# Turning the first group of probabilities in the middle of a half projection, and copying it out behind the next step's exponentials

## The chip, the core and the metric

The kernel runs on one core of a Trainium2 chip. The metric is the device time of one launch in microseconds, as the median of timed runs. Five engines work in parallel, each through its own queue in order: TensorE (PE, matmuls and transposes), VectorE (DVE), ScalarE (ACT), GpSimd (POOL) and SyncE (SP, here only DMA). They wait for each other by semaphores (`wait_ge`, `then_inc`).

## The reference

Two layers over a sequence of 1024 positions with 1024 features, float32. Each layer adds a mixer and a gated feed-forward part to `h`:

```
def hybrid_mixer(h, pos, w_in, ...):
    proj = h @ w_in                       # h is the normed input
    aq, ak, av, bq, bk, bv, cb, cc, ch = jnp.split(proj, SPLITS, axis=-1)
    # A: 4 heads of 64, rotary on q and k, mixture of three dilated causal windows
    o_a = dilated_mixture_attention(aq, ak, av)
    # B: 4 heads, each with two causal softmaxes over the same v of 128
    o_b = (softmax(q1 k1) - lam * softmax(q2 k2)) v, then rms_norm
    # C: 256 channels of a gated convolution over 3 positions
    o_c = cb * causal_dwconv(cc * ch, conv_w)
    return jnp.concatenate([o_a, o_b, o_c], axis=-1) @ w_out
```

The change lies in the attention of A and B and in the projections `h @ w_in` that run beside it.

## The kernel before

Features lie on the 128 partitions, positions along the free axis. All matrix products of the projections are done in three passes (`three_pass`, L813 to L816): high part by high part, low part of the data, low part of the weights, each 128x128 by 128x512. A half projection (`project_half`, L818) makes 128 features for 512 positions: 8 row blocks (`KT` = 8) x 3 passes = 24 matmuls into one bank of the accumulation memory.

Attention is done in six units of 128 features (`ATTENDING` = 6): units 0 and 1 are dilated (two heads of 64 each, `j` = 0, 1, whose probabilities are turned and attended separately), units 2 to 5 are plain (two softmaxes of one head, mixed into one matrix of probabilities). Unit 5 is `FINAL`. Each unit runs over eight steps `i` (`QB` = 8) of 128 queries against `(i + 1) * 128` keys. `g` counts steps over everything.

A step has these parts:

- TensorE: `scores` of the next step; `attend_group` of a group left over from the step before; `turn_group` of the first group (transposes of up to four 128x128 blocks of probabilities into the single bank `TURNED`, L1101); one half projection for a later unit (not in `FINAL`, where rows of the output projection stand in its place); then the remaining groups: `turn_group` of group `m + 1` ahead of `attend_group` of group `m` (L1114). In steps 4 to 7 a plain unit has two groups and a dilated one four; below that one and two.
- VectorE: `tops` (L1760): scores plus mask into `prob`, with the row maximum, as soon as the scores of the next step are there; `shares` (L1768 to L1777): reciprocals, and in plain units the mixing of the two softmaxes into `prob` (`prob_ready`); then the evacuation of the half projection (L1628). After the evacuation of step 1, it rotates Q of the unit that is being projected (`rotate`, L1715: L1718, L1720, L1721, L1723), after that of step 3 it rotates K.
- ScalarE: `keep_turned` (L1405): copies a turned group out of `TURNED` into one of two buffers (`turned_out`); `exps` (L1459): the two exponentials of the next step, each after its `tops`; `keep_head`. At step 6 `keep_q`, at step 7 `cross_k` (two copies of K for the next unit, L1452, L1453).
- GpSimd splits each weight tile into high and low part when the slot is free; SyncE loads the tiles.

`turn_group` waits for the probabilities (`exp_done` or `prob_ready`) and for the bank (`turned_out` of the group before). `attend_group` waits for `turned_out` of its own group. `project_half(n, t, b, between)` already takes a dictionary of things to issue ahead of row block `k`. `exps(g + 1, i + 1)` waits for `top_done` of step `g + 1`. ScalarE's queue before:

```
g, many = step_of(layer, u, i), len(groups(i, dilated))
keep_turned(g, i, dilated, 0)
if i == 0:
    keep_v()
if i < QB - 1:
    exps(g + 1, i + 1)
...
for n in range(1, many):
    keep_turned(g, i, dilated, n)
```

Of the kernel before, what the change touches and what calls it, by code (L numbers as in the profile page):

```python
# [18 lines left out]
KT = D_MODEL // P  # L19
# [100 lines left out]
FINAL = ATTENDING - 1  # L120
# [106 lines left out]
def build(nc, x_t, positions, stream, vectors, first_g, rope, identity, causal, dilation, out_t):  # L227
# [7 lines left out]
    with ctx:  # L235
# [84 lines left out]
        def bank(b, n=1):  # L320
            return ps[:, b:b + n, :].rearrange("p b t -> p (b t)")
# [3 lines left out]
        PROJ, SCORE, TURNED, HEAD = 0, 2, 6, 7  # L325
# [14 lines left out]
        def groups(i, dilated):  # L340
            return [(j, b, min(4, i + 1 - b)) for j in ((1, 0) if dilated else (0,)) for b in range(0, i + 1, 4)]
# [5 lines left out]
        def turning_step(u):  # L347


            return 1 if u == FINAL else 0  # L350
# [105 lines left out]
        def step_of(layer, u, i):  # L456
            return (layer * ATTENDING + u) * QB + i
# [6 lines left out]
        def plain_steps(layer, u, i):  # L464

            return (layer * B_UNITS + u - A_UNITS) * QB + i + 1
# [314 lines left out]
        def _(pe):  # L781
# [4 lines left out]
            def next_tile():  # L786

                n = tile[0]
                tile[0] += 1
                return n  # L790
# [4 lines left out]
            def ready(n):  # L795
                pe.wait_ge(w_ready, n + 1)
                return slot_of(n)
# [6 lines left out]
            def take_bank(b):  # L804
                if b in held:
                    pe.wait_ge(evac_done, held[b] + 1)

            def half_ends(b, instruction):
                instruction.then_inc(half_done, 1)
                held[b] = half[0]  # L810
                half[0] += 1

            def three_pass(out, s, w, hi, lo, start, stop):  # L813
                pe.matmul(out, w_hi[:, s, w], hi, start=start, stop=False)  # L814
                pe.matmul(out, w_hi[:, s, w], lo, start=False, stop=False)  # L815
                return pe.matmul(out, w_lo[:, s, w], hi, start=False, stop=stop)  # L816

            def project_half(n, t, b, between={}):  # L818

                s = ready(n)  # L820
                take_bank(b)
                for k in range(KT):
                    if k in between:
                        between[k]()
                    ended = three_pass(bank(b), s, slice(k * P, (k + 1) * P), x_hi[:, k, halves_of_t[t]],
                                       x_lo[:, k, halves_of_t[t]], k == 0, k == KT - 1)
                half_ends(b, ended)

            def out_rows(n, t, b, units, start, stop, between={}):

                s = slot_of(n)
                for u in units:
                    if u in between:
                        between[u]()
                    hi, lo = mixed[u]
                    ended = three_pass(bank(b), s, slice(u * P, (u + 1) * P), hi[:, halves_of_t[t]],
                                       lo[:, halves_of_t[t]], start and u == units[0], stop and u == units[-1])
                return ended
# [253 lines left out]
            def turn_group(g, i, dilated, layer, u, n):  # L1092
                j, b0, blocks = groups(i, dilated)[n]
                if dilated:
                    pe.wait_ge(exp_done, 2 * g + 2 - j)
                else:
                    pe.wait_ge(prob_ready, plain_steps(layer, u, i))
                if turned[0]:
                    pe.wait_ge(turned_out, turned[0])
                for b in range(blocks):  # L1100
                    ended = pe.transpose(ps[:, TURNED, b * P:(b + 1) * P], prob[:, g % 2, j, (b0 + b) * P:(b0 + b + 1) * P],  # L1101
                                         eye[:, :])
                ended.then_inc(turned_done, 1)
                turned[0] += 1
# [29 lines left out]
            def attention(layer):  # L1134
# [9 lines left out]
                n = next_tile()  # L1144
# [4 lines left out]
                for u in range(ATTENDING):  # L1149
                    dilated = u < A_UNITS  # L1150
                    for i in range(QB):
                        g, todo = step_of(layer, u, i), groups(i, dilated)
# [13 lines left out]
                        if u == FINAL and i == 0:  # L1166
                            n = next_tile()
# [4 lines left out]
                        if u == FINAL and i == 1:  # L1172
# [5 lines left out]
                            out_rows(n, 1, PROJ + 1, MIX_ORDER[:3], True, False)  # L1178
                            pe.wait_ge(mix_by_pool, layer * len(SPLIT_BY_POOL) + 4)
                            out_rows(n, 0, PROJ, MIX_ORDER[3:4], False, False)  # L1180
                        turn_group(g, i, dilated, layer, u, 0)
                        if i == 0:

                            pe.wait_ge(evac_done, first_half + PROJECTED_V[u])
# [1 line left out]
                        if u < FINAL:  # L1186
                            if i % 2 == 0:
                                n = next_tile()
                            project_half(n, i % 2, PROJ + i % 2)
                        elif i == 2:  # L1190
                            pe.wait_ge(mix_by_pool, len(SPLIT_BY_POOL) * (layer + 1))
                            pe.wait_ge(mix_lo_done, layer + 1)
                            out_rows(n, 0, PROJ, MIX_ORDER[4:-1], False, False)
                            pe.wait_ge(penultimate_lo, 2 * (layer + 1))
                            half_ends(PROJ, out_rows(n, 0, PROJ, MIX_ORDER[-1:], False, True))
                            half_ends(PROJ + 1, out_rows(n, 1, PROJ + 1, MIX_ORDER[3:], False, True))
                        elif i > 2:
                            t = (i + 1) % 2
                            if t == 0:
                                n = next_tile()  # L1200
                                ready(n)
                            take_bank(PROJ + t)
                            if i < QB - 1:
                                half_ends(PROJ + t, out_rows(n, t, PROJ + t, MIX_ORDER, True, True))
                            else:

                                out_rows(n, t, PROJ + t, MIX_ORDER, True, False)
# [82 lines left out]
        def _(act):  # L1290
# [114 lines left out]
            def keep_turned(g, i, dilated, n):  # L1405
                size = groups(i, dilated)[n][2] * P
                act.wait_ge(turned_done, turned[0] + 1)
                act.activation(turned_groups[turned[0] % 2][:, 0:size], ps[:, TURNED, 0:size], ACT.Copy)\
                   .then_inc(turned_out, 1)
                turned[0] += 1  # L1410
# [44 lines left out]
            def exps(g, i):  # L1455
                for j in (1, 0):
                    act.wait_ge(top_done, 2 * g + 2 - j)
                    scores = prob[:, g % 2, j, 0:(i + 1) * P]
                    act.activation(scores, scores, ACT.Exp, bias=neg_top[:, g % 2, j:j + 1], scale=-1.0,  # L1459
                                   accum_out=total[:, g % 2, j:j + 1]).then_inc(exp_done, 1)  # L1460
# [29 lines left out]
            def attention(layer):  # L1490
                attended = layer * ATTENDING
                keep_first(layer)
                exps(step_of(layer, 0, 0), 0)
                for u in range(ATTENDING):
                    dilated = u < A_UNITS
                    for i in range(QB):
                        g, many = step_of(layer, u, i), len(groups(i, dilated))
                        keep_turned(g, i, dilated, 0)
                        if i == 0:
                            keep_v()  # L1500
                        if i < QB - 1:
                            exps(g + 1, i + 1)
                        if u == 0 and i == 0:
                            keep_q(attended, halves_of_t[1])
                            cross_k(attended, halves_of_t[1])
                        if u < FINAL and i == QB - 2:
                            keep_q(attended + u + 1)
                        if u < FINAL and i == QB - 1:
                            cross_k(attended + u + 1)
                        if u and i == turning_step(u):  # L1510
                            keep_mix(layer, u - 1)
                        if u == FINAL and i == 0:
                            split_second_channel(layer)
                            scale_heads(layer)
                        for n in range(1, many):
                            keep_turned(g, i, dilated, n)
                            if u < FINAL and i == QB - 1 and n == max(1, many - 2):
                                exps(g + 1, 0)
                        keep_head(g, i, u)
                keep_mix(layer, FINAL)  # L1520
# [793 lines left out]
```

## Time and profile before

| What | Value |
|---|---|
| median of 3 timed runs | 2505.93 us (2505.64 to 2508.2) |
| the profiled execution, own time | 2507.96 us |
| its span, first to last instruction | 2506.2 us |
| TensorE busy | 2414.8 us, 96% |
| VectorE busy | 1500.1 us, 60% |
| ScalarE busy | 889.0 us, 35% |
| GpSimd busy | 1199.1 us, 48% |
| mean granted TensorE clock | 0.991 |

The profile comes from one execution. Its span is 1.8 us shorter than the time of that same execution; start and end outside the engines make the rest. Busy shares are averages over attention, output projection and feed-forward, which have different limits.

### The profile page before, as it was taken

To read this page: it belongs to the slowest core of one execution; us is meant where nothing else is said; L and a number is where in the kernel's file an instruction comes from. 1 tells how busy PE (TensorE), PEld (TensorE's weight loads), DVE (VectorE), ACT (ScalarE), POOL (GpSimd) and SP (SyncE) were. 2 spreads that over 40 slices of the span, in tenths; PEclk is the share of its full clock that TensorE was granted. 3 is DMA by queue.
4 is the path that set the end of the run, shared out by engine and by line. 5 is a ranking of instruction groups with operands and counts; after the bars stand their busy time and mean duration, and the time that the engine had idled before them with its cause. 6 is when DMAs were issued, how large, how long until landed. Compare 5 with 4: busy or idle time off the path is not lost.

```text
span 2506.2 us, 31227 instructions
## 1 busy us (share of the span) xinstructions
PE 2414.8 (96%) x11564; PEld 2003.7 (80%) x11564; DVE 1500.1 (60%) x2160; ACT 889.0 (35%) x1708; POOL 1199.1 (48%) x787
## 2 busy tenths in 40 slices
PE   7999999998999999999999999989989999999998
PEld 6888888777788888888778888878778888888886
DVE  8654677547555555555685566783575555555555
ACT  4344444424332233332423344452342222222333
POOL 3211122447666666666421211241686666666665
PEclk9999999999999999999999999999999999999999
DMA  4010011221111111111220010121211111111111
GB/s 146 27 30 27 30 34 43 90 65 34 51 51 51 51 51 62 56 51 54 102 76 26 26 34 26 34 74 39 59 56 62 51 51 51 51 51 51 51 51 67
DMA packets 55750, 131.35 MB, mean 52 GB/s; under 512 B 4784, under 2 KB 24368, under 8 KB 55600
## 3 DMA queue, kind: packets, MB, share of 16 engines
q1 hardware_dynamic: 54016, 128.07, 15.5%
q8 instruction: 93, 1.52, 0.2%
q10 hardware_dynamic: 1584, 1.28, 0.2%
q14 instruction: 57, 0.47, 0.1%
HBM read 119.64 MB, written 9.44 MB: 52 GB/s over the span
## 4 chain that ended last, share of the span: by engine, by line
PE 71%; DVE 19%; ACT 4%; issue 2%; POOL 2%; DMA 1%; DVEq 0%; POOLq 0%; SPq 0%; ACTq 0%
PE ps L843 14%; PE ps L844 13%; PE ps L845 13%; PE ps L814 7%; PE ps L816 7%; PE ps L815 7%; DVE k_next L2069 4%; PE ps L1114 4%; PE ps L1101 3%; DVE h L1720 1%; PE ps L1088 1%; PE ps L1089 1%; DVE k_next L2076 1%; DVE q_next L1690 1%; DVE padded L2041 1%
## 5 line engine op out<-in xcount | busy, mean ns | idle before, releaser
L594 POOL CAST w_hi<-stage 128x1024 fp32r<-128x1024 f32 x68 | 73.5, 1081 | 791.8 <-PE ps L816 732.2
L629 POOL TENSOR_TENSOR w_lo<-more_stage,w_hi 128x512 fp32r<-128x512 f32 x204 | 297.5, 1458 | 214.5 <-ACT w_hi L1534 196.0
L814 PE MATMUL ps<-x_hi,w_hi 128*128 128x512 f32 x928 | 375.8, 405 | 5.6 <-DVE q_next L1628 4.6
L629 POOL TENSOR_TENSOR w_lo<-stage,w_hi 128x512 fp32r<-128x512 f32 x186 | 268.9, 1446 | 202.2 <-ACT w_hi L1534 184.8
L816 PE MATMUL ps<-x_hi,w_lo 128*128 128x512 f32 x928 | 365.4, 394 | 0.0
L815 PE MATMUL ps<-x_lo,w_hi 128*128 128x512 f32 x928 | 364.5, 393 | 0.0
L1648 DVE TENSOR_TENSOR h<-ps,h 128x1024 f32<-128x1024 f32 x160 | 194.1, 1223 | 192.2 <-PE ps L845 189.3
L843 PE MATMUL ps<-mix,w_hi 128*128 128x512 f32 x708 | 279.7, 395 | 10.2 <-DVE h L1648 7.5
L843 PE MATMUL ps<-T_hi,w_hi 128*128 128x512 f32 x688 | 270.6, 393 | 9.6 <-DVE q_next L2041 8.0
L844 PE MATMUL ps<-mix,w_hi 128*128 128x512 f32 x708 | 276.4, 390 | 0.0
L845 PE MATMUL ps<-mix,w_lo 128*128 128x512 f32 x708 | 276.4, 390 | 0.0
L844 PE MATMUL ps<-T_lo,w_hi 128*128 128x512 f32 x688 | 269.7, 392 | 0.0
L845 PE MATMUL ps<-T_hi,w_lo 128*128 128x512 f32 x688 | 269.6, 392 | 0.0
L843 PE MATMUL ps<-B_hi,w_hi 128*128 128x512 f32 x552 | 216.5, 392 | 2.9 <-ACT padded L1326 1.1
L845 PE MATMUL ps<-B_hi,w_lo 128*128 128x512 f32 x552 | 214.9, 389 | 0.0
L844 PE MATMUL ps<-B_lo,w_hi 128*128 128x512 f32 x552 | 214.8, 389 | 0.0
L1534 ACT ACTIVATE w_hi<-more_stage 128x512 fp32r<-128x512 f32 x188 | 113.7, 626 | 281.1 <-PE ps L845 139.2
L814 PEld LDWEIGHTS ps<-x_hi,w_hi 128*128 128x128 f32 x928 | 176.2, 190 | 42.1 <-issue 6.5
L816 PEld LDWEIGHTS ps<-x_hi,w_lo 128*128 128x128 f32 x928 | 176.0, 190 | 38.7
L815 PEld LDWEIGHTS ps<-x_lo,w_hi 128*128 128x128 f32 x928 | 176.5, 190 | 35.7 <-issue 1.2
L1534 ACT ACTIVATE w_hi<-stage 128x512 fp32r<-128x512 f32 x180 | 109.1, 627 | 269.0 <-PE ps L845 134.6
L1459 ACT ACTIVATE prob<-prob,neg_top 128x128 f32<-128x128 f32 (+3 forms) x192 | 147.3, 772 | 127.6 <-DVE neg_top L1760 127.2
(241 smaller groups left out, 4639.3 us busy)
## 6 DMA issues: line engine op xcount, KB each, us to landing
stage<-stream SPq DMA_DIRECT2D x112, 512.0 KB, 3.7
more_stage<-stream SPq DMA_DIRECT2D x68, 512.0 KB, 4.3
h<-x_t SPq DMA_DIRECT2D x16, 512.0 KB, 6.8
stage<-stream SPq DMA_DIRECT2D x18, 448.0 KB, 4.7
saved_h<-h SPq DMA_DIRECT2D x8, 512.0 KB, 6.0
h<-saved_h SPq DMA_DIRECT2D x8, 512.0 KB, 3.3
out_t<-h SPq DMA_DIRECT2D x16, 256.0 KB, 2.1
stage<-stream SPq DMA_DIRECT2D x18, 64.0 KB, 4.9
```

Source lines behind the costliest of these rows:

```text
L629: pool.tensor_tensor(block_of(w_lo, n), raw, block_of(w_hi, n).bitcast(f32), ALU.subtract)\
L814: pe.matmul(out, w_hi[:, s, w], hi, start=start, stop=False)
L815: pe.matmul(out, w_hi[:, s, w], lo, start=False, stop=False)
L816: return pe.matmul(out, w_lo[:, s, w], hi, start=False, stop=stop)
L843: pe.matmul(out, block_of(w_hi, n)[:, columns], hi, start=start, stop=False)
L844: pe.matmul(out, block_of(w_hi, n)[:, columns], lo, start=False, stop=False)
L845: return pe.matmul(out, block_of(w_lo, n)[:, columns], hi, start=False, stop=stop)
L1114: ended = pe.matmul(ps[:, HEAD, at:at + wide], turned_groups[count % 2][:, (b - b0) * P:(b - b0 + 1) * P], v_cur[:, b, dims], start=b == 0 ...
L1459: act.activation(scores, scores, ACT.Exp, bias=neg_top[:, g % 2, j:j + 1], scale=-1.0, accum_out=total[:, g % 2, j:j + 1]).then_inc(exp_do ...
L1534: act.activation(block_of(w_hi, at), raw_block(layer, n), ACT.Copy).then_inc(block_hi, 1)
L1648: dve.tensor_tensor(h[:, m, :], bank(DOWN + 2 * (m % 2), 2), h[:, m, :], ALU.add)\
L2069: dve.scalar_tensor_tensor(k_next[:, :], padded[:, PAD - back:PAD - back + SEQ], tap, k_next[:, :], ALU.mult, ALU.add).then_inc(dve_seq, 1)
```

## The change

In every step but a unit's first, and in every unit but the last, the first group is turned ahead of row block 4 of the half projection instead of ahead of the projection. ScalarE copies that group out behind the exponentials of the next step instead of ahead of them. In step 0 of each unit and in the whole of unit `FINAL` the order is as before.

```diff
@@ TensorE, attention @@
-                        turn_group(g, i, dilated, layer, u, 0)
+
+                        def turn():
+                            turn_group(g, i, dilated, layer, u, 0)
+
+                        if i == 0 or u == FINAL:
+                            turn()
                         if i == 0:
...
                             if i % 2 == 0:
                                 n = next_tile()
-                            project_half(n, i % 2, PROJ + i % 2)
+                            project_half(n, i % 2, PROJ + i % 2, {KT // 2: turn} if i else {})
@@ ScalarE, attention @@
-                        keep_turned(g, i, dilated, 0)
+                        if i == 0 or u == FINAL:
+                            keep_turned(g, i, dilated, 0)
                         if i == 0:
                             keep_v()
                         if i < QB - 1:
                             exps(g + 1, i + 1)
+                        if i and u < FINAL:
+                            keep_turned(g, i, dilated, 0)
                         if u == 0 and i == 0:
```

## Rows read from the trace of the kernel before

**Rows 1.** The page: engines' busy time, and the chain that ended last by engine.
```profile
PE 2414.8 (96%) x11564; PEld 2003.7 (80%) x11564; DVE 1500.1 (60%) x2160; ACT 889.0 (35%) x1708; POOL 1199.1 (48%) x787
...
PE 71%; DVE 19%; ACT 4%; issue 2%; POOL 2%; DMA 1%; DVEq 0%; POOLq 0%; SPq 0%; ACTq 0%
```

**Rows 2.** Waits of TensorE: us in total, times, longest.
```profile
PE ps L1101 <- DVE prob L1777: 24.1, 20, 3.8
```

**Rows 3.** Timeline, layer 0, plain unit 3, steps 2 and 3: start, duration, engine, line.
```profile
316.36 0.49 ACT L1408 ACTIVATE padded<-ps 128x384 f32<-128x384 f32 x1 [0.54 <-PE ps L1101]
316.76 2.61 DVE L1720 TENSOR_TENSOR h<-h,sin_t 128x1024 f32<-128x1024 f32 x1
...
320.54 1.23 DVE L1723 TENSOR_TENSOR q_next<-q_next,h 128x1024 f32<-128x1024 f32 x1
...
321.66 0.83 PE L1114 MATMUL ps<-v_cur,padded 128*128 128x128 f32 x6
...
323.75 0.19 ACT L1459 ACTIVATION_READ_ACCUMULATOR prob<-prob,neg_top 128x1 f32 x1
323.84 0.35 ACT L1472 ACTIVATE heads<-ps,total_share 128x128 f32<-128x128 f32 x1
...
325.23 0.66 PE L1101 MATMUL ps<-eye,prob 128*128 128x128 f32 x4 [1.15 <-DVE prob L1777]
```

**Rows 4.** Timeline, layer 0, plain unit 3, steps 4 and 5.
```profile
334.11 0.60 ACT L1408 ACTIVATE padded<-ps 128x512 f32<-128x512 f32 x1 [1.13 <-PE ps L1101]
...
339.40 0.27 PE L1101 MATMUL ps<-eye,prob 128*128 128x128 f32 x1
...
341.24 0.26 ACT L1408 ACTIVATE padded<-ps 128x128 f32<-128x128 f32 x1
...
342.90 0.66 PE L1101 MATMUL ps<-eye,prob 128*128 128x128 f32 x4 [0.48 <-DVE prob L1777]
```

**Rows 5.** Timeline, layer 0, dilated unit 1, steps 2 and 4.
```profile
173.03 0.49 PE L1101 MATMUL ps<-eye,prob 128*128 128x128 f32 x3
...
174.58 0.47 ACT L1408 ACTIVATE padded<-ps 128x384 f32<-128x384 f32 x1
...
191.40 0.27 PE L1101 MATMUL ps<-eye,prob 128*128 128x128 f32 x1
...
191.96 0.25 ACT L1408 ACTIVATE padded<-ps 128x128 f32<-128x128 f32 x1
...
193.02 0.60 ACT L1408 ACTIVATE padded<-ps 128x512 f32<-128x512 f32 x1 [0.81 <-PE ps L1101]
...
193.77 0.30 PE L1101 MATMUL ps<-eye,prob 128*128 128x128 f32 x1 [0.61 <-ACT padded L1408]
```

**Rows 6.** Timeline, layer 0, plain unit 3, step 7.
```profile
360.10 0.60 PE L1101 MATMUL ps<-eye,prob 128*128 128x128 f32 x4
360.45 0.47 PE L814 MATMUL ps<-x_hi,w_hi 128*128 128x512 f32 x1
...
362.61 1.06 ACT L1453 ACTIVATE k_twice<-k_next 64x1024 fp32r<-64x1024 f32 x1
...
366.02 0.22 PE L1088 MATMUL ps<-k_twice,q_split 128*128 128x128 f32 x1
```

**Rows 7.** Timeline of TensorE: three instructions with more than 2 us idle ahead.
```profile
45.87 1.05 PE L988 MATMUL ps<-ones,q_next 128*128 128x1 f32 x8 [2.43 <-DVE q_next L1690]
...
77.75 0.47 PE L814 MATMUL ps<-x_hi,w_hi 128*128 128x512 f32 x1 [2.05 <-DVE q_next L1628]
...
1311.36 0.77 PE L814 MATMUL ps<-x_hi,w_hi 128*128 128x512 f32 x1 [2.57 <-DVE q_next L1628]
```

**Rows 8.** Stretches of 5 us: span, busy by engine, granted clock, DMA share, GB/s.
```profile
45.00:50.00 5.00, 3.24 (x17) 2.50 (x17) 4.55 (x19) 0.00 (x0) 0.00 (x0) 1.00 0.05 19
75.00:80.00 5.00, 2.95 (x14) 2.34 (x13) 4.58 (x14) 0.92 (x4) 0.00 (x0) 0.91 0.00 0
80.00:85.00 5.00, 5.00 (x18) 3.89 (x18) 0.48 (x3) 1.18 (x4) 0.00 (x0) 0.74 0.00 0
1310.00:1315.00 5.00, 3.64 (x9) 2.99 (x10) 2.78 (x8) 1.31 (x4) 0.00 (x0) 0.66 0.01 3
```

## The prediction

> **What bounds the kernel now.** I read the page first. TensorE is busy for 96% of the span and holds 71% of the chain that ended last, VectorE 19%, ScalarE 4% [rows 1]. So TensorE sets the time wherever it runs without a break, and a change that gives it no less work can gain only from its waits. The list of who waited for whom comes next, since it gives the upper bound of a gain: TensorE waits for the mixed probabilities (L1777) ahead of a turn 20 times, 24.1 us [rows 2]. The timeline places these 20. Twelve lie where the change acts, in each of the units 2 to 4 of both layers: one of 1.15 us at step 3 [rows 3] and one of about 0.48 us at step 5 [rows 4], 6 x 1.63 = 9.8 us. The other eight (24.1 - 9.8 = 14.3 us) lie at a unit's step 0 or in the last unit, where the order stays. Within the stretch that the diff touches, no more than 9.8 us can be gained.
>
> Why those twelve waits exist matters more. In step 1 of a unit, VectorE takes out the second half of Q and then rotates it, 1024 columns in four operations; in step 3 it does the same for K. The table multiplication alone takes 2.61 us, and the last operation ends at 321.77 [rows 3]. VectorE's queue runs in order, so the row maxima of the next step (`tops`) stand behind the rotation, and ScalarE's exponentials behind them. In rows 3 TensorE ends the half projection of step 2 and starts to attend at 321.66, while ScalarE is through with the exponentials of step 3 only about 323.84, where its next instruction starts. Today that lateness shows only as the 1.15 us wait in step 3, because the copy that step 2 itself needs (L1408, 316.36) had been made before the exponentials.
>
> **The change part by part.** No work goes or comes: the same transposes and copies, and no DMA moves. Two orders change in 70 steps (5 units x 7 steps x 2 layers). GpSimd's and SyncE's queues are not passed, and GpSimd's weight splits are released by the ends of half projections as before.
>
> (a) TensorE: the first group is turned after four of the eight row blocks of the projection. The probabilities are there by then in every step (they were late by 1.15 us at most, four row blocks take about 2.7 us), so the 9.8 us of waits go. Gain 9.8.
>
> (b) ScalarE: `keep_turned` of the first group stands behind `exps(g + 1, i + 1)`. Queued behind it on ScalarE are the Q or K copies, the other groups and `keep_head`; who waits for it is TensorE, which needs this copy for `attend_group` of the first group, and already for the next turn where there are more groups (one bank). The question for each step is whether exponentials and copy end before the projection does. I put this against the timeline for all 70 steps:
> - Steps 1, 3, 5 and 6: the exponentials end 1.3 to 4.9 us before the projection, less the copy of at most 0.60. Hidden; the tightest is step 1 of unit 4, where a convolution on VectorE comes first, still with 0.9 us to spare.
> - Step 2, behind the rotation of Q, plain unit: ScalarE is free at 323.84, the copy takes 0.49 (that of 316.36), and from the end of a copy to the TensorE instruction that waited for it is 0.15 us (193.02 + 0.60 to 193.77) [rows 3, 5]. TensorE goes on at 324.48 instead of 321.66: 2.82 us.
> - Step 4, behind the rotation of K, plain: 341.24 + 0.60 + 0.15 = 341.99 against 339.40 [rows 4]: 2.59 us.
> - The same in dilated units: step 2, 174.58 + 0.49 + 0.15 = 175.22 against 173.03, 2.19 us; step 4, 191.96 + 0.60 + 0.15 = 192.71 against 191.40, 1.31 us [rows 5].
>
> Both ends of this chain hang on TensorE's own projection end two halves earlier, so a stall does not shorten the next one. There are six plain and four dilated units: 6 x (2.82 + 2.59) + 4 x (2.19 + 1.31) = 32.5 + 14.0 = 46.5 us. Losses.
>
> (c) Step 7 has no exponentials in that place, but the copy now waits for the turn in the middle and `cross_k` stands behind it. The projection would start at 360.10, where the turn starts now. The copy starts 2.72 us (12 matmuls, half of the 24 that run from 360.45 to 366.02) plus 0.60 of the turn later, at about 363.45, and ends 0.60 later; two K copies of 1.06 end at 366.2, plus 0.15 against 366.02 [rows 6]: 0.3 us. It counts in the four dilated units; in the plain ones the next unit's step 0 has a wait of about 0.9 us or more at its turn that takes it in. 1.2 us; bounds 0 and 10 x 0.3.
>
> (d) In step 1 of unit 0 the projection waits for its bank (77.75 and 1311.36) [rows 7]. The turn ran ahead of this wait and now runs after it: 2 x 0.35 = 0.7 us.
>
> Sum of the waits: 46.5 + 1.2 + 0.7 - 9.8 = +38.6 us.
>
> (e) TensorE's clock. This is the cost that before shows only at other places, so I bound it. Long idle stretches of TensorE of a size like 2.2 to 2.8 us: 2.05 us before 77.75 and 2.57 us before 1311.36, and after both the granted clock is at the lower level (1.2 of 2.4 GHz) for a while; 2.43 us before 45.87, and there it stays at 1.00 [rows 7, 8]. Adding up what is missing from 1.00: 5 x (0.09 + 0.26) = 1.75 and 5 x 0.34 = 1.7 us of work lost for each fall. Twelve waits of 2.59 or 2.82 and four of 2.19 make 16; the four of 1.31 I leave out, since none of the twelve of 1.15 and 0.48 had a fall. Lower bound 0, upper bound 16 x 1.7 = 27 us; I take the two thirds that rows 7 show, 11 falls, 18.7 us.
>
> The Trainium skill (TensorE: Matmul & The Clock Gate, Why this matters for your kernels) advises to leave no idle gap above about 3 us between bursts of matmuls. By that, none of the new waits would lower the clock and the sum would end at (d). The gaps of 2.05 and 2.57 us here did cost clock, so I go by the rows.
>
> Total: 38.6 + 18.7 = +57.3 us. The profiled execution took 2507.96 us with a span of 2506.2 (1.8 us around it, which does not change), so 2565.3 on its own basis; the three timed runs have a median of 2505.93, 2.0 below it, so 2563 us. About 0.2% (5 us) is what a measurement of this kernel can tell from no change.
>
> **Rivals.**
> - R1, the waits come but the clock holds. For it: the 2.43 us gap without a fall. Against it: the two with one. 2505.93 + 38.6 = 2544.5.
> - R2, all 16 waits or more bring a fall, or a fall lasts longer (two gaps of some 3.8 us had their probabilities late too, in the last unit): 38.6 + 27 = 2571.5, and above 2576 if several last twice as long.
> - R3, the rotations get quicker. The 2.61 us for the table multiplication is 1.4 us more than that of its neighbour operations of 1.2, and GpSimd splits weights at that time. If the shifted order parted them, each of the 20 waits would be 1.4 shorter or gone: 46.5 - 16 x 1.4 - 4 x 1.31 = 18.9 instead of 46.5, no falls, total 18.9 + 1.2 + 0.7 - 9.8 = +11, 2517. Against it: GpSimd's split and the rotation are both released by the end of the same projection, also after the change.
> - R4, other side, faster: exponentials end in time, the copy is hidden everywhere, and only the waits of (a) go: 2505.93 - 9.8 = 2496. It decides at the point where ScalarE is free 2.8 us earlier in step 2 and 2.6 earlier in step 4. Nothing in the diff moves the rotation, so the rows speak against it.
> - R5, no change beyond the measurement: waits of (b) only about 10 us in sum. This takes half a microsecond for each instead of 2.3.
>
> **How the numbers follow.** Forecast with 4 to 16 falls, up to two of them of double length (2551 to 2576): 0.66. R1, with 0 to 3 falls and the sum of the waits up to 3 us lower (2541 to 2551): 0.14. R2's upper part (above 2576): 0.08. R3 and partial forms of it (2511 to 2541): 0.07. R5: 0.02. R4: 0.03. The range 2541 to 2576 holds 0.80. Slower 0.66 + 0.14 + 0.08 + 0.07 = 0.95, same 0.02, faster 0.03.
>
> **What the changed kernel's profile would show.** (a) right: the wait of L1101 for L1777 falls from 24.1 to about 14.3 us with 8 entries. (b) right: new waits of TensorE for the copy L1408 of about 46 us in 20 entries, at steps 2 and 4 of the first five units, 2.6 to 2.8 us in plain and 2.2 and 1.3 us in dilated ones, ahead of `attend_group` or a turn directly behind the projection. (c) right: scores of the next unit 0.3 us late at step 7. (e) right: about 11 stretches with the clock at the lower level that before does not have. The prediction is wrong if ScalarE's exponentials for the next step end before the half projection in steps 2 and 4, or if the clock falls in clearly fewer or more places.

## The result and the profile after

The changed kernel takes 2562.0 us (median of 4 runs, 2560.7 to 2564.42) against 2505.78 us before: a ratio of 1.0222, 95% interval 1.0206 to 1.0238. The change makes the kernel 56 us slower. The forecast was 2563 us.

The profiled execution took 2560.7 us with a span of 2558.9, 52.7 us more than the span before. Its page has the same instructions as before, with TensorE busy 20.6 us longer; TensorE's share of the chain is the same as in [rows 1], and VectorE gives one point to ScalarE:

```profile
PE 2435.4 (95%) x11564; PEld 2011.6 (79%) x11564; DVE 1501.0 (59%) x2160; ACT 892.3 (35%) x1708; POOL 1199.9 (47%) x787
...
PE 71%; DVE 18%; ACT 5%; POOL 3%; issue 3%; DMA 1%; DVEq 0%; SPq 0%; POOLq 0%; ACTq 0%
```

The waits of TensorE (us in total, times, longest; line numbers have moved: L1413 is the copy L1408, L1785 the mixing L1777, L1768 the maxima L1760, L1728 the table multiplication L1720):

```profile
PE ps L1101 <- ACT padded L1413: 30.8, 26, 2.4
PE ps L1114 <- ACT padded L1413: 16.4, 8, 2.6
PE ps L1101 <- DVE prob L1785: 12.4, 8, 3.8
```

The wait for the mixed probabilities fell from 24.1 us in 20 entries [rows 2] to 12.4 in 8. In its place TensorE waits 47 us for ScalarE's copy, where it waited 4.6 + 0.6 us before. The same place as [rows 3], plain unit 3 of layer 0, step 2 (timeline; start, duration, engine, line):

```profile
338.06 1.23 DVE L1731 TENSOR_TENSOR q_next<-q_next,h 128x1024 f32<-128x1024 f32 x1
339.20 0.68 DVE L1768 CUSTOM_DVE_ANT_0 prob<-ps,causal_mask 128x512 f32<-128x512 f32 x1
...
339.93 0.72 ACT L1464 ACTIVATE prob<-prob,neg_top 128x512 f32<-128x512 f32 x1 [6.59 <-DVE neg_top L1768]
...
341.26 0.19 ACT L1464 ACTIVATION_READ_ACCUMULATOR prob<-prob,neg_top 128x1 f32 x1
341.35 0.47 ACT L1413 ACTIVATE padded<-ps 128x384 f32<-128x384 f32 x1
341.96 0.91 PE L1114 MATMUL ps<-v_cur,padded 128*128 128x128 f32 x6 [2.63 <-ACT padded L1413]
```

To be read from the top: the rotation ends, the maxima follow, ScalarE stands 6.59 us for them with a copy behind it that could have been made 4.8 us before (the turn in the middle ends at 336.58, the copy starts at 341.35), then makes the exponentials and only then the copy, and TensorE has stood idle for 2.63 us. Step 4 of the same unit answers to [rows 4]:

```profile
359.99 0.19 ACT L1464 ACTIVATION_READ_ACCUMULATOR prob<-prob,neg_top 128x1 f32 x1
360.08 0.57 ACT L1413 ACTIVATE padded<-ps 128x512 f32<-128x512 f32 x1
...
360.80 0.30 PE L1101 MATMUL ps<-eye,prob 128*128 128x128 f32 x1 [2.40 <-ACT padded L1413]
```

Dilated units wait 1.93 us at step 2 and 1.02 at step 4, in place of none in [rows 5]. All 20 new waits lie in steps 2 and 4 of the first five units. The granted clock (5 us stretches; span, busy by engine, clock, DMA share, GB/s) falls after some of them and not after others; [rows 8] had this only elsewhere:

```profile
265.00:270.00 5.00, 4.43 (x18) 3.94 (x19) 3.24 (x7) 2.07 (x7) 0.00 (x0) 0.66 0.00 0
285.00:290.00 5.00, 3.95 (x16) 3.66 (x17) 2.51 (x5) 1.18 (x4) 0.00 (x0) 0.66 0.00 0
340.00:345.00 5.00, 3.04 (x19) 2.73 (x19) 3.59 (x9) 3.02 (x9) 0.00 (x0) 1.00 0.00 0
360.00:365.00 5.00, 4.20 (x17) 3.84 (x18) 3.05 (x6) 0.94 (x4) 0.00 (x0) 0.66 0.00 0
```

Ten such falls are new, five in each layer: after all six waits of 2.4 us in step 4 of the plain units, after two of six of 2.63 us and two of four of 1.93 us. Added up over the stretches, each of the ten is 1.7 us of missing clock. Other falls, in the kernel before too (behind its wait of 3.82 us at 455.62), are 3.4 us, twice as much.

### The profile page after: what moved, and what is told of

It reads as the page before. It is cut to its first block, busy times and chain, and to the rows that moved or that the text cites. A ratio compares the mean times of both kernels' runs of the same rounds, so it can differ in the third digit from the quotient of the medians.

```text
span 2558.9 us, 31227 instructions
## 1 busy us (share of the span) xinstructions
PE 2435.4 (95%) x11564; PEld 2011.6 (79%) x11564; DVE 1501.0 (59%) x2160; ACT 892.3 (35%) x1708; POOL 1199.9 (47%) x787
## 3 DMA queue, kind: packets, MB, share of 16 engines
q10 hardware_dynamic: 1584, 1.28, 0.2%
## 4 chain that ended last, share of the span: by engine, by line
PE 71%; DVE 18%; ACT 5%; POOL 3%; issue 3%; DMA 1%; DVEq 0%; SPq 0%; POOLq 0%; ACTq 0%
PE ps L843 14%; PE ps L845 14%; PE ps L844 14%; PE ps L814 6%; PE ps L816 6%; PE ps L815 6%; PE ps L1114 4%; DVE k_next L2077 3%; PE ps L1101 2%; DVE h L1728 2%; PE ps L1088 2%; PE ps L1089 2%; ACT prob L1464 2%; DVE h L1726 1%; DVE q_next L1698 1%
## 5 line engine op out<-in xcount | busy, mean ns | idle before, releaser
L814 PE MATMUL ps<-x_hi,w_hi 128*128 128x512 f32 x928 | 381.0, 411 | 6.0 <-DVE q_next L1636 5.1
```

## The experiments

Each kernel was timed beside the kernel before on the same chip. The median of the kernel before lay between 2505.8 and 2508.7 us from one group of runs to the next, so that kernels of different groups are better compared by their ratios. All edits are against the changed kernel unless said otherwise.

| Kernel | median us | ratio to before (95%) |
|---|---|---|
| changed kernel | 2562.0 | 1.0222 (1.0206 to 1.0238) |
| turn only | 2540.8 | 1.0128 (1.0113 to 1.0143) |
| copy only | 2566.3 | 1.0234 (1.0218 to 1.0249) |
| copy early in steps 2 and 4 | 2502.0 | 0.9977 (0.9968 to 0.9987) |
| waits filled | 2547.7 | 1.0157 (1.0142 to 1.0172) |
| only steps 2 and 4 changed | 2565.3 | 1.0221 (1.0206 to 1.0236) |
| rotation behind the maxima | 2499.9 | 0.9964 (0.9950 to 0.9978) |
| late turn in 3 and 5 only | 2496.3 | 0.9956 (0.9944 to 0.9969) |
| the same and step 0 | 2493.3 | 0.9942 (0.9929 to 0.9956) |
| before, rotation behind the maxima | 2493.3 | 0.9946 (0.9932 to 0.9959) |
| the last two together | 2490.8 | 0.9932 (0.9919 to 0.9944) |

### Which half of the change costs

Turn only: ScalarE's queue as before.

```diff
-                        if i == 0 or u == FINAL:
-                            keep_turned(g, i, dilated, 0)
+                        keep_turned(g, i, dilated, 0)
...
-                        if i and u < FINAL:
-                            keep_turned(g, i, dilated, 0)
```

> Only TensorE's half of the change: the first group is turned in the middle of the projection, ScalarE copies it out ahead of the next exponentials, as before the change. Theory T (the loss comes from the copy standing behind late exponentials in steps 2 and 4): no wait of 2 us and more at these steps, no additional fall of the clock. The waits for the probabilities (11.7 us of the changed kernel's gain) go, a turn in the middle costs 0.07 us in each of 70 steps (5 us), and step 7 is late by 0.4 (4 us, half of it taken in). But the exponentials of the odd steps now wait for the middle of the projection, VectorE takes the half of step 3 out 1.5 to 2 us later and rotates K later, and the group left over from step 4 is copied out behind these exponentials: 6 x 1.3 us. Sum about +3, 2509 us. Rival M (the turn in the middle breaks the run of matmuls and is itself the loss): stays near the changed kernel, 2550 us or more.

It took 2540.8 us, 32 more than I expected; both theories missed. The waits at steps 2 and 4 are gone as T says, but ten others came, at step 6, with this timeline in dilated unit 1 of layer 0:

```profile
218.47 0.60 PE L1101 MATMUL ps<-eye,prob 128*128 128x128 f32 x4
...
219.10 0.60 ACT L1413 ACTIVATE padded<-ps 128x512 f32<-128x512 f32 x1 [2.74 <-PE ps L1101]
...
219.60 1.14 ACT L1464 ACTIVATE prob<-prob,neg_top 128x1024 f32<-128x1024 f32 x1
...
222.93 1.05 ACT L1453 ACTIVATE q_split<-q_next 64x1024 fp32r<-64x1024 f32 x1
...
224.01 0.49 ACT L1413 ACTIVATE padded<-ps 128x384 f32<-128x384 f32 x1
...
224.64 0.63 PE L1101 MATMUL ps<-eye,prob 128*128 128x128 f32 x4 [1.66 <-ACT padded L1413]
```

ScalarE idles 2.74 us for the turn in the middle, then makes two exponentials and two Q copies, and the second group's copy (224.01) stands behind all four. The cause is the same as in the changed kernel, a copy behind other work in an in-order queue, in a place that I had not costed. TensorE waits 10.9 + 10.9 us for the copy, against 4.6 + 0.6 us before. The mean clock is 0.983 against 0.991. Six falls came with it, behind all six of these ten waits that are 1.66 us or longer; the four behind 1.66 us in the dilated units are of the long kind, so the six are some 17 us of missing clock.

Copy only: TensorE's order as before.

```diff
-                        if i == 0 or u == FINAL:
-                            turn()
+                        turn()
...
-                            project_half(n, i % 2, PROJ + i % 2, {KT // 2: turn} if i else {})
+                            project_half(n, i % 2, PROJ + i % 2, {})
```

> Only ScalarE's half of the change: the turn stays ahead of the projection, the copy of the first group goes behind the next exponentials. T: the same waits at steps 2 and 4 and the same sort of clock falls as in the changed kernel, without the 0.07 us of each turn in the middle (5 us) and without the late step 7 (2 to 3 us): about 2554 us. Rival M: the loss goes with the turn, about 2506 us.

It took 2566.3 us: rival M is refuted, since ScalarE's half alone costs as much as the whole change. The 33 us that the turn alone costs are another loss, by waits at step 6 that the changed kernel does not have. The waits here are those of the changed kernel:

```profile
PE ps L1101 <- ACT padded L1412: 31.6, 26, 2.4
PE ps L1114 <- ACT padded L1412: 16.4, 8, 2.7
```

It was 12 us above my number. Its mean clock is 0.979 against 0.985; over the span that is 2567.4 x 0.021 - 2558.9 x 0.015 = 15.5 us more of missing clock, so more and longer falls of the clock at the same waits make up the difference. Behind the 20 waits there are 13 falls instead of ten, five of them of the long kind, and two of the 13 stand behind waits of 1.12 and 1.13 us (117.44 and 1465.56).

### Which steps

The order of ScalarE as before in steps 2 and 4 alone:

```diff
-                        if i == 0 or u == FINAL:
+                        if i in (0, 2, 4) or u == FINAL:
                             keep_turned(g, i, dilated, 0)
...
-                        if i and u < FINAL:
+                        if i not in (0, 2, 4) and u < FINAL:
                             keep_turned(g, i, dilated, 0)
```

> The changed kernel, but in steps 2 and 4 of each unit ScalarE copies the first group out ahead of the next exponentials, as before the change; all else as changed. T: all of the new waits of 1.9 to 2.6 us and all ten new clock falls go (42 + 16 us), what stays is the gain of 11.7 us from the probabilities, the 5 us of the turns in the middle and 2 us at step 7: 2501 us, and 2500 to 2504. A rival by which each of the 70 copies behind the exponentials costs something: 70 - 20 = 50 of them left, 5/7 of the loss, 2545 us.

2502.0 us: 20 of the 70 steps carry all of the loss, and the rest of the change is a small gain. The waits show it:

```profile
PE ps L1101 <- DVE prob L1785: 12.4, 8, 3.9
...
PE ps L1101 <- ACT padded L1413: 4.6, 12, 0.6
```

The complement, both halves of the change in steps 2 and 4 only:

```diff
-                        if i == 0 or u == FINAL:
+                        if not (i in (2, 4) and u < FINAL):
                             turn()
...
-                            project_half(n, i % 2, PROJ + i % 2, {KT // 2: turn} if i else {})
+                            project_half(n, i % 2, PROJ + i % 2, {KT // 2: turn} if i in (2, 4) and u < FINAL else {})
...
-                        if i == 0 or u == FINAL:
+                        if not (i in (2, 4) and u < FINAL):
                             keep_turned(g, i, dilated, 0)
...
-                        if i and u < FINAL:
+                        if i in (2, 4) and u < FINAL:
                             keep_turned(g, i, dilated, 0)
```

> The kernel before, with both halves of the change only in steps 2 and 4 of the first five units (20 of 70 steps), the complement of the run that left ScalarE's order there alone. T: the waits of 42 us come, with 8 to 14 clock falls of 1.6 us, and since TensorE is late by then the twelve waits for the probabilities in steps 3 and 5 go all the same (9.8 us); 20 turns in the middle cost 1.4 us: 2506 + 42 + 18 - 10 + 1 = 2557 us, 2552 to 2564. Rival (the loss is spread over the 70 steps): 2506 + 2/7 of 56 = 2522 us.

2565.3 us, as much as the whole change; the waits for the copy are 30.7 and 16.4 us. It is 8 us above my number, and has 13 falls behind the 20 waits, three more than the changed kernel, of which three are of the long kind: as much as 16 short ones, where my number had 11. Two of the 13 stand behind waits of 1.00 us in step 4 of dilated unit 1 (202.01 and 1461.84); behind the first the clock reads 0.95 (200 to 205) and 0.71 (205 to 210). Such waits I had left out of the sum.

### Why the exponentials are late

VectorE's rotation behind the maxima of the next step, the copy still behind the exponentials:

```diff
                             tops(layer, u, i + 1)
+                            if u < FINAL and i in (2, 4):
+                                rotate(q_next if i == 2 else k_next)
...
-                        if u < FINAL and i == 1:
-                            rotate(q_next)
-                        if u < FINAL and i == 3:
-                            rotate(k_next)
```

> The changed kernel, and on VectorE the rotation of Q and of K moved behind the row maxima of the next step (rotation at step 2 behind the maxima for step 3, and at step 4 behind those for step 5), so that the exponentials come early in steps 2 and 4 too. T (the copy is late only because the exponentials stand behind maxima that stand behind a rotation): the waits of 1.9 to 2.6 us for the copy and the ten clock falls go although the copy still stands behind the exponentials: about 2502 us, as the run with the copy early in 2 and 4. The mixing for steps 3 and 5 ends as late as now, but the turn in the middle covers it. Rival (the place behind the exponentials costs by itself): 2545 us or more. Rival (the lateness moves on to the mixing and to the taking out of the halves): 2515 to 2530 us.

2499.9 us: with the copy still behind the exponentials, the waits for it at steps 2 and 4 are gone (4.6 and 0.6 us are left, as before the change), once the exponentials in front of it are in time. This is the chain of the prediction shown by its other end. The timeline of unit 3, step 2, also shows something that I did not look for:

```profile
317.60 0.69 DVE L1768 CUSTOM_DVE_ANT_0 prob<-ps,causal_mask 128x512 f32<-128x512 f32 x1 [0.33 <-PE ps L1089]
...
318.83 1.38 DVE L1726 STREAM_SHUFFLE h<-q_next 128x1024 f32<-128x1024 f32 x1
...
319.06 0.71 ACT L1464 ACTIVATE prob<-prob,neg_top 128x512 f32<-128x512 f32 x1
...
320.25 1.23 DVE L1728 TENSOR_TENSOR h<-h,sin_t 128x1024 f32<-128x1024 f32 x1
```

The table multiplication takes 1.23 us instead of 2.61 [rows 3].

### The clock by itself

Work that nobody reads, put into the waits, so that they end at the same time but TensorE is busy in them:

```diff
+                            if i in (2, 4):
+                                take_bank(PROJ + 1)
+                                for k in range(4 if dilated and i == 4 else 8):
+                                    pe.matmul(bank(PROJ + 1), w_hi[:, slot_of(n), k * P:(k + 1) * P],
+                                              x_hi[:, k, halves_of_t[0]], start=True, stop=True)
```

> The changed kernel with idle work added: behind the half projections of steps 2 and 4 TensorE makes 8 extra matmuls of 128x512 (4 in step 4 of the dilated units) into the other projection bank, which nothing reads; 0.227 us each, 1.8 us (0.9 us), less than the wait that follows. T with the clock as a cost of its own: the waits keep their end, idle time shrinks to under 1 us, the granted clock stays at 1.00 there, and the ten falls of 1.6 us go: 2562 - 16 = 2546 us. If the falls cost nothing of their own (they only lie where time is lost anyway): 2562 us, no change. If extra work prolongs the step: above 2562 us, up to 2562 + 20 x 1.7 = 2596.

2547.7 us with 144 matmuls more: 14 us faster than the changed kernel. In plain unit 3 the waits of steps 2 and 4 end 18.84 us apart in the changed kernel (341.96 and 360.80) and 18.85 us in this one (336.36 and 355.21), so the added work did not move their ends. The stretches with the ends of these waits and those behind them read 1.00. For step 4 of unit 3, where the changed kernel has a fall from 361 on:

```profile
355.00:360.00 5.00, 4.79 (x28) 4.30 (x29) 3.77 (x7) 2.04 (x8) 0.00 (x0) 1.00 0.00 0
360.00:365.00 5.00, 5.00 (x30) 4.23 (x29) 2.23 (x4) 2.04 (x5) 0.63 (x1) 1.00 0.02 3
```

None of the ten falls is left (the mean clock is 0.991, as before the change). So of the 56 us some 14 are the clock, a cost of its own on top of the waits; by the ratios (1.0222 less 1.0157) it is 16 us, with an uncertainty of about 5.

### What the change is worth without its harm

The change only where the wait for the probabilities is, in steps 3 and 5 of plain units, everything else as before. The same four lines are edited, with another condition:

```diff
-                        if i == 0 or u == FINAL:
+                        if not (i in (3, 5) and not dilated and u < FINAL):
...
-                        if i and u < FINAL:
+                        if i in (3, 5) and not dilated and u < FINAL:
```

> The kernel before, with both halves of the change only in steps 3 and 5 of the plain units 2 to 4 (12 of 70 steps), where the turn waits for its probabilities and the next exponentials end 1.6 to 2.3 us ahead of the projection's end. T: the twelve waits (9.8 us) go, 12 turns in the middle cost 0.07 each (1 us), no new waits, no clock falls: 2505.8 - 9 = 2497 us. Rival: VectorE's lateness is only passed on to the next rotation, and the gain is given back at step 4 or later in the unit: 2505 us. Rival M: slower than 2506.

2496.3 us, as T says: the twelve waits are gone (14.3 us in 8 entries are left) and nothing is given back later. And with step 0 of units 3 and 4 added:

```diff
+        def late_turn(u, i):
+            return A_UNITS <= u < FINAL and (i in (3, 5) or i == 0 and u > A_UNITS)
```

> As the one before, and also in step 0 of the plain units 3 and 4 (4 more steps), where the turn waits 0.91 and 1.55 us for its probabilities. T: another 2 x (0.91 + 1.55) - 4 x 0.07 = 4.6 us: 2492.5 us. Rival: what follows in step 0 (the unit's V and the turned heads of the last unit share ScalarE) takes the gain back: as the one before, 2497 us.

2493.3 us, as T says, although its interval overlaps with that of the kernel without step 0; that the step counts is shown by the waits. The trace still has four of TensorE's waits for the mixing, all in places that were not touched:

```profile
PE ps L1104 <- DVE prob L1788: 9.4, 4, 3.8
```

Last, the shorter multiplication seen above. The kernel before, with nothing but the rotation moved (the diff above, with `before` as its base):

> The kernel before with nothing of the change, only VectorE's rotations moved behind the next step's maxima (steps 2 and 4). In the run that had this on top of the change, the table multiplication took 1.23 us instead of 2.6 there, since it no longer met GpSimd's weight split. If it is so here, the mixing for step 3 ends about 1.4 us earlier less 0.5 to 1 us that the rotation now waits for the scores, and the waits of 1.15 us at step 3 shrink to about 0.5 while those of 0.48 at step 5 go: 2505.8 - 6 = 2500 us. If the rotation starts later by as much as it gets shorter: no change, 2506 us.

2493.3 us, more than twice the gain that I expected. By the starts of the scores each plain unit is 0.30 (step 2), 1.31 (step 3) and 0.69 us (step 5) shorter, 6 x 2.3 = 13.8 us in all; the wait view, with 1.15 and 0.48 us, shows less of it, as its idle time begins at a modelled end. All twelve waits in steps 3 and 5 are gone without any late turn (14.3 us in 8 entries are left), and the view of the table multiplication (count, min/median/max in ns) tells why. First the kernel before, then this one:

```profile
L1720 DVE TENSOR_TENSOR h<-h,sin_t x28: 693/2580/2618, 50.7 to 1637.7; 128x1024 f32<-128x1024 f32 x20, 128x512 f32<-128x512 f32 x8
```

```profile
L1720 DVE TENSOR_TENSOR h<-h,sin_t x28: 691/1226/2489, 50.6 to 1626.2; 128x1024 f32<-128x1024 f32 x20, 128x512 f32<-128x512 f32 x8
```

Both together:

> The kernel with the late turn in steps 3 and 5 of the plain units and in step 0 of units 3 and 4 (2493 us), and the rotations moved as in the run before this one. The late turns already cover the waits that the move could shorten, so nothing is left to gain: 2493 us, within 2 us. If VectorE's earlier end also shortens the waits in step 0 that remain: 2490 us.

2490.8 us, 0.7% below the kernel before and the fastest of all. The intervals of the last two overlap with that of the step-0 kernel, so that the last 2.5 us are not certain. The wait for the mixing is still 9.4 us in 4 entries, as in the step-0 kernel, so the shorter waits of step 0 that the second expectation names did not come. The moved rotation also changes what the late turn is worth. Alone it gives 2493.3 us; with the whole change on top of it, 2499.9 us (0.9946 and 0.9964, in different groups and with overlapping intervals). Once the exponentials and the mixing are in time, the whole change has next to nothing left to gain.

## Why the prediction was right

Going by the starts of a step's scores in both timelines, the delay of the changed kernel grows in unit 3 of layer 0 from 17.52 us (step 2) to 20.10, 18.84, 21.64 and 22.35 (steps 3 to 6): +2.58, -1.26, +2.80, +0.71. The last two hold a fall of the clock. The 1 us between forecast and median is closer than the steps are, and partly luck: on the profiled execution the forecast is 2565.3 us against 2560.7, 4.6 us too much, and 3.3 us of that are made up for because the kernel before was profiled 2.0 us above its median and the changed one 1.3 us below.

- (a) Right in kind, a little larger. The twelve waits are gone; step 0 of units 3 to 5 lost 0.4, 0.2 and 0.4 us more of its wait, which is how the late step 7 is taken in.
- (b) Right in place, number and size. 20 waits at the steps named: 2.63, 2.41, 1.93 and 1.0 us in the wait view against 2.82, 2.59, 2.19 and 1.31 forecast, 42 us against 46.5. That view counts from the modelled end of the last matmul; going by the starts of scores the dilated steps lose 2.2 and 1.28 us, as forecast. In a plain unit, waits less the gain of (a) come to 2.58 - 1.26 + 1.97 = 3.3 us against 3.8 (1.97 is 2.61 - 0.64 for steps 4 and 5 of unit 3 in the kernel with filled waits, where no fall lies in them). Together 6 x 3.3 + 4 x 3.5 = 34 us against 36.7. The two experiments on steps 2 and 4 and the one on the rotation show the chain.
- (c) Right in kind; 0.37 us in plain and 0.5 in dilated units against 0.3. Half of the 24 matmuls from 360.45 to 366.02 is 2.79 us and not 2.72, which makes 0.07 us of the difference. Step 7 of unit 3, to be read beside [rows 6]: the scores start right behind the second K copy.

```profile
385.87 0.60 ACT L1413 ACTIVATE padded<-ps 128x512 f32<-128x512 f32 x1 [2.48 <-PE ps L1101]
...
387.59 1.06 ACT L1458 ACTIVATE k_twice<-k_next 64x1024 fp32r<-64x1024 f32 x1
...
388.74 0.30 PE L1088 MATMUL ps<-k_twice,q_split 128*128 128x128 f32 x1 [0.15 <-issue]
```

  Net of what step 0 takes in, 2.4 us against 1.2.
- (d) Forecast 0.7; the table of starts shows +0.14 and +0.23 at the two places, 0.4.
- (e) 10 falls against 11. What one costs: two units that differ only in a fall at step 2 differ by 2.85 + 0.10 - (2.58 - 1.26) = 1.6 us; at step 4 it is 2.80 + 0.71 - 1.97 = 1.54 us (1.7 forecast). In sum 16 us against 18.7, and the filled waits measured 14 to 16. The number of falls was luck in part. The two thirds came from three idle stretches; the kernel before has three more of such a length, of 1.92, 1.94 and 2.71 us (541.21, 1773.71, 2488.59), and only the last had a fall, so with them it is half, or 8 falls. And two kernels with the same 20 waits had 13 falls each. Where I was too narrow: I left out waits of 1.3 us, but the kernel before has a fall behind one of 1.38 us (33.82), and the experiments had falls behind waits of 1.66, 1.13, 1.12 and 1.00 us.
- Not foreseen: a turn in the middle costs 0.07 to 0.1 us for itself, seen in the steps without waits (1, 6, and 3 and 5 of dilated units), some 2 us there. And unit 5 gave 2.8 us back at its wait of 3.8 us: behind it the kernel before has a long fall in layer 0 and a short one in layer 1, the changed kernel a short one and none.

On the profiled execution this sums to 34 + 16 + 2.4 + 0.4 + 2 - 2.8 = 52 us against 52.7 measured. The timed runs of the changed kernel have a mean clock of 0.983 to 0.985 and differ by up to 3.7 us, with the lowest clock in the longest; their median lies 1.3 us above the profiled one. The page's advice on gaps in the Trainium skill (TensorE: Matmul & The Clock Gate, Why this matters for your kernels), by which none of these waits would have cost clock, is not borne out here: ten waits of 1.93 to 2.63 us did, and one of 3.79 us did not.

Of the rivals, R1 (the clock holds) falls with the ten stretches at the lower level, R4 and R5 with the 20 waits. R2 did not happen in the changed kernel, with ten falls and none of them long, but its two halves, more falls and longer ones, came in the copy-only kernel and in the one with only steps 2 and 4 changed. R3 did not happen in the changed kernel (2.58 us for the multiplication, as before), for the reason given: the split and the rotation start together. But its mechanism is real, as the moved rotation shows.

## What to carry to other kernels

In an in-order queue, an instruction whose input is ready should not be placed behind one that waits for a longer chain; before moving it, put for every step the end of the work in front of it beside the moment at which its reader wants it, as one backlog (here a rotation) in one step out of four is enough to make a loss of the whole. A wait of the engine that sets the time costs twice if the clock falls in it, so a 2 us wait was worth 3.5 us here. And where a wait is seen at one step, look for the operation that made the queue late: moving that one (the rotation, 4 lines) gave 14 us, which is more than the 9.8 us of waits that the change was aimed at.

## What the runs showed of the hardware

- VectorE's multiplication of 128x1024 by the table took 2.61 us when it started within GpSimd's weight split (GpSimd: 315.88, 2.40 us; VectorE: 316.76, 2.61 us, which ends 1.09 us behind the split), and 1.23 us when it started behind it (GpSimd: 317.80, 2.41 us; VectorE: 320.25). This holds for every rotation: 20 of 20 in the kernel before and 20 of 20 in the changed one lie in a split and take 2.55 to 2.63 us, and 20 of 20 in each of the two kernels with the rotation moved lie outside one and take 1.22 to 1.23 us. GpSimd's own duration was the same in both. I take it that VectorE waited for the split to end; no run took GpSimd's split away to show it by itself.
- Whether the clock falls behind an idle stretch of TensorE is not settled by the stretch's length near 1 to 4 us. The three kernels with the same 20 waits (the changed one, copy only, only steps 2 and 4) have 4 falls behind 12 waits of 1.0 to 1.1 us, 6 behind 12 of 1.9 to 2.0 us, 14 behind 18 of 2.4 us and 12 behind 18 of 2.63 us. Each fall behind these waits is either 1.7 or 3.4 us of missing clock. In the changed kernel even a wait of 3.79 us, in unit 5 of layer 1, left the clock at 1.00 (timeline, then the stretches of that wait and behind it):

```profile
1742.42 0.55 PE L1101 MATMUL ps<-eye,prob 128*128 128x128 f32 x3 [3.79 <-DVE prob L1785]
```

```profile
1740.00:1745.00 5.00, 2.58 (x13) 2.19 (x14) 4.90 (x7) 1.17 (x3) 1.95 (x1) 1.00 0.93 306
1745.00:1750.00 5.00, 5.00 (x32) 4.36 (x30) 3.21 (x8) 1.56 (x7) 1.53 (x2) 1.00 0.81 229
```

- With the same waits, two kernels differed by 0.006 in mean clock and by some 15 us of missing clock, so a forecast of the number of falls is good to a few falls.
